# A hybrid attention trunk in fp32: value products as two 64-column halves in one bank, and sums over keys by additions on DVE and GpSimd

## The chip, the cores and the metric

The kernel runs on one core of a Trainium2 chip. The metric is the device time of one execution in microseconds (us). TensorE (PE) multiplies into PSUM, which has 8 banks of 512 fp32 columns per partition; weight loads (PEld) run beside it. VectorE (DVE), ScalarE (ACT) and GpSimd (POOL) compute, and the queue of SyncE (SP) starts most DMAs. Every engine works through its own instructions in order and waits on semaphores for the others.

## The reference, cut to what matters

The reference is a trunk of two layers over 128 context tokens and 1024 latent tokens. In each layer there are 12 attention heads of width 64 beside a Fourier mixer, then an output projection and a feed-forward block. Six heads are MLA (query and key width 96), six GQA (width 64). The latent queries attend to 128 cached context keys and to 1024 latent keys; the context queries only to the context.

```python
def one_block(qi):
    s = jnp.einsum('bqhgd,bkhd->bhgqk', qi, k, preferred_element_type=jnp.float32) * scale
    p = jax.nn.softmax(s, axis=-1)
    return jnp.einsum('bhgqk,bkhe->bqhge', p.astype(v.dtype), v)
```

The changed code computes the exponentials, their product with the values, and their sum over the keys; the division by that sum comes later, before the output projection.

## The kernel before, in words

**One head.** Scores are made transposed: keys on the partitions, queries along the columns. The keys are 10 tiles of 128 (tile 0 is the context, tiles 1 to 9 are read by the latent queries). A head is 19 steps: for each of two halves of 512 latent queries the nine key tiles, and one step for the context. In a step `scores` fills one bank (MLA: three fp32r products at lines 1782 to 1784, for the high and low parts of the operands; GQA: two, at 2056 and 2057), ACT takes the exponential into `p_t` (line 1211), and `products` multiplies it in fp32 with the values (line 2072). The values tile has 65 columns: 64 values and one column of ones, so that row 65 of the result is the sum over the keys. A product in fp32 is two matmul instructions in the trace. Scores are two steps ahead of products, in two banks.

**The next head's maximum.** Between these steps PE also computes `max_scores` of the next head (line 2095): eight tiles of 128 latent queries by 1152 keys, in three banks, and a ninth for the context. DVE reduces each tile to a column of `neg_max` (line 1606), and the next tile waits until the banks are read. Then `max_rows` turns the columns into a row with transposes against the identity (line 2104), and ACT copies that row into the operands of the next head (line 1229), where it enters the scores as one more contraction row. So the next head's scores start only after this copy.

**High and low parts.** `highs` on DVE rounds queries and keys to fp32r (lines 1597, 1599), GpSimd makes the remainders, the "lows" (lines 924, 928 for MLA; 937, 943 for GQA). The maximum of a GQA head needs the query low (`ga` holds high and low rows), that of an MLA head does not.

**Sums for a later modulation.** In layer 0 alone, heads (p, half) with p from 1 to 4 and (5, 0) carry one chunk each of a matrix-vector product for the next layers' modulation: nine chunks. DVE accumulates 16 operations into `ada_acc` (`ada_sums`, lines 1638 and 1640), and in the head after it PE turns the result (`ada_turn`, 8 small products in fp32, line 1823) and DVE adds a bias (`ada_add`, line 1615). The semaphore for the 16 operations is `late_mac`. I call the heads that hold such a turn turn heads: 8 with a maximum behind them and the last head of the layer.

**Order.** Nothing is scheduled at run time. The order of each engine is the order in which the code issues it; the heads p = 2 to 4 run in a loop with the same order.

## Time and profile before

| | |
|---|---|
| median of 3 runs (lowest to highest) | 3616.26 us (3615.49 to 3621.76) |
| profiled execution, span | 3619.6 us; no other time of it is given |
| PE busy / DVE / ACT / POOL | 95% / 48% / 20% / 22% |
| attention of layer 0, of layer 1 | about 400 to 822 us, about 2197 to 2602 us |
| mean granted TensorE clock | 0.967 of 2.4 GHz |

A row of the timeline reads: start, duration, engine, line, operation, output and inputs, shape, count; in brackets the idle time before it and what ended that. Matmuls are pipelined, so the start of the next one, not the duration, tells how long one holds PE. A row for several instructions gives the time from the first start to the last end.

### The profile page before, as it was taken

To read this page: it belongs to the slowest core of one execution; us is meant where nothing else is said; L and a number is where in the kernel's file an instruction comes from. 1 tells how busy PE (TensorE), PEld (TensorE's weight loads), DVE (VectorE), ACT (ScalarE), POOL (GpSimd) and SP (SyncE) were. 2 spreads that over 40 slices of the span, in tenths; PEclk is the share of its full clock that TensorE was granted. 3 is DMA by queue.
4 is the path that set the end of the run, shared out by engine and by line. 5 is a ranking of instruction groups with operands and counts; after the bars stand their busy time and mean duration, and the time that the engine had idled before them with its cause. 6 is when DMAs were issued, how large, how long until landed. Compare 5 with 4: busy or idle time off the path is not lost. (4 is left out here: it accounts for less than half of the span.)

```text
span 3619.6 us, 47533 instructions
## 1 busy us (share of the span) xinstructions
PE 3431.4 (95%) x17816; PEld 2962.2 (82%) x17816; DVE 1742.1 (48%) x2892; ACT 736.7 (20%) x1335; POOL 788.4 (22%) x430
## 2 busy tenths in 40 slices
PE   7898899998999999999989988999898999999998
PEld 5887555557889999999988875555588999999998
DVE  7436366653365555555564364333235343334433
ACT  4212333332210000000032133433413000000001
POOL 1311111121232232323122111111221323223220
PEclk9998899998999999999999998999999999999999
DMA  5434434222122222222213434212120111111111
GB/s 190 135 106 120 130 103 124 86 56 86 44 79 66 69 71 64 64 75 63 64 43 125 129 117 96 54 40 59 54 81 25 46 41 46 35 46 45 36 35 52
DMA packets 306210, 271.25 MB, mean 75 GB/s; under 512 B 65778, under 2 KB 268292, under 8 KB 306100
## 3 DMA queue, kind: packets, MB, share of 16 engines
q1 hardware_dynamic: 277248, 234.28, 22.3%
q10 hardware_dynamic: 28852, 35.49, 2.7%
q8 instruction: 71, 1.16, 0.1%
q14 instruction: 39, 0.32, 0.0%
HBM read 221.81 MB, written 48.02 MB: 75 GB/s over the span
## 5 line engine op out<-in xcount | busy, mean ns | idle before, releaser
L1782 PE MATMUL ps<-h_hi,w_hi 128*128 128x384 f32 (+1 forms) x3072 | 1063.7, 346 | 49.7 <-DVE h_lo L1389 32.0
L1783 PE MATMUL ps<-h_lo,w_hi 128*128 128x384 f32 (+1 forms) x3072 | 1041.3, 339 | 0.0
L1784 PE MATMUL ps<-h_hi,w_lo 128*128 128x384 f32 (+1 forms) x3072 | 1040.1, 339 | 0.0
L1782 PEld LDWEIGHTS ps<-h_hi,w_hi 128*128 128x128 f32 (+1 forms) x3072 | 580.7, 189 | 69.5 <-issue 30.4
L1783 PEld LDWEIGHTS ps<-h_lo,w_hi 128*128 128x128 f32 (+1 forms) x3072 | 580.9, 189 | 11.7 <-issue 1.3
L1784 PEld LDWEIGHTS ps<-h_hi,w_lo 128*128 128x128 f32 (+1 forms) x3072 | 580.3, 189 | 3.2
L1703 DVE SCALAR_TENSOR_TENSOR x<-ps,lmod,x 128x384 f32<-128x384 f32 (+2 forms) x768 | 369.5, 513 | 332.9 <-PE ps L1784 332.8
L1606 DVE TENSOR_REDUCE neg_max<-ps 128x1 f32<-128x1152 f32 (+1 forms) x216 | 266.8, 1239 | 274.4 <-PE ps L2095 265.0
L1741 DVE TENSOR_TENSOR wk<-ps,wk 128x384 f32<-128x384 f32 x132 | 73.6, 557 | 670.3 <-PE ps L1784 666.0
L1279 ACT ACTIVATE wk<-ps 128x384 f32<-128x384 f32 x132 | 64.7, 492 | 1479.6 <-PE ps L1784 1460.6
L1211 ACT ACTIVATE p_t<-ps 128x512 f32<-128x512 f32 (+1 forms) x456 | 264.5, 580 | 483.6 <-PE ps L1784 257.6
L1782 PE MATMUL ps<-act_hi,w_hi 128*128 128x384 f32 x1056 | 358.6, 340 | 0.0
L1784 PE MATMUL ps<-act_hi,w_lo 128*128 128x384 f32 x1056 | 356.5, 338 | 0.0
L975 POOL CAST w_hi<-w_stage 128x1024 fp32r<-128x1024 f32 x120 | 125.6, 1046 | 1054.2 <-PE ps L1784 890.0
L1783 PE MATMUL ps<-act_lo,w_hi 128*128 128x384 f32 x1056 | 355.1, 336 | 0.0
L977 POOL TENSOR_TENSOR w_lo<-w_stage,w_hi 128x1024 fp32r<-128x1024 f32 x120 | 288.5, 2404 | 9.6
L908 POOL CAST w_hi<-w_stage 128x1024 fp32r<-128x1024 f32 (+2 forms) x64 | 67.2, 1051 | 832.5 <-PE ps L1784 218.4
L2072 PE MATMUL ps<-p_t,mv 128*65 128x512 f32 (+1 forms) x456 | 229.2, 584 | 1.5 <-ACT p_t L1211 1.5
L2072 PE MATMUL ps<-p_t,gv 128*65 128x512 f32 (+1 forms) x456 | 225.5, 577 | 1.2 <-ACT p_t L1211 1.2
L1783 PEld LDWEIGHTS ps<-act_lo,w_hi 128*128 128x128 f32 x1056 | 198.9, 188 | 0.0
L1784 PEld LDWEIGHTS ps<-act_hi,w_lo 128*128 128x128 f32 x1056 | 198.6, 188 | 0.0
L1782 PEld LDWEIGHTS ps<-act_hi,w_hi 128*128 128x128 f32 x1056 | 198.3, 188 | 0.0
(257 smaller groups left out, 4161.3 us busy)
## 6 DMA issues: line engine op xcount, KB each, us to landing
w_stage<-in_w_ffn_gate SPq DMA_DIRECT2D x44, 512.0 KB, 3.8
w_stage<-in_w_ffn_up SPq DMA_DIRECT2D x44, 512.0 KB, 3.8
w_stage<-in_w_ffn_down SPq DMA_DIRECT2D x44, 512.0 KB, 3.3
f_buf<-in_w_ada SPq DMA_DIRECT2D x176, 128.0 KB, 2.1
ada_buf<-in_w_ada SPq DMA_DIRECT2D x36, 512.0 KB, 6.5
s_in<-ev_p ACTq DMA_DIRECT2D x66, 192.0 KB, 2.0
w_stage<-in_w_in SPq DMA_DIRECT2D x24, 512.0 KB, 3.8
ada_w<-in_w_ada SPq DMA_DIRECT2D x4, 2048.0 KB, 17.8
```

The costliest lines, as they stand in the source:

```text
L908: pool.tensor_copy(w_hi[:, s, 0:w], w_in_st[:, st, 0:w]).then_inc(unit_hi, 1)
L975: pool.tensor_copy(w_hi[:, s, :], w_in_st[:, st, :]).then_inc(unit_hi, 1)
L977: pool.tensor_tensor(w_lo[:, s, :], w_in_st[:, st, :], w_hi[:, s, :].bitcast(F32), ALU.subtract).then_inc(unit_split, 1)
L1211: nc.scalar.activation(p_t[:, (half * STEPS + i) % 2, 0:w], s_bank(half, i)[:, 0:w], ACT.Exp)\
L1279: nc.scalar.activation(wk[:, j % 2, :], ps[:, 2 * g, 0:GW], ACT.Silu).then_inc(silu_done, 1)
L1606: nc.vector.tensor_reduce(neg_max[:, t:t + 1], ps_flat[:, max_at:max_at + w], AX_X, ALU.max, negate=True).then_inc(max_done, 1)
L1703: ins = nc.vector.scalar_tensor_tensor(out=x[:, m, c0:c1], in0=ps[:, bank, c0 - g * GW:c1 - g * GW], scalar=lmod[:, gate + m, c:c + 1], in ...
L1741: nc.vector.tensor_tensor(wk[:, 2 + j % 2, :], ps[:, 2 * g + 1, 0:GW], wk[:, j % 2, :], ALU.mult)\
L1782: nc.tensor.matmul(out, wh, xh, start=first, stop=False)
L1783: nc.tensor.matmul(out, wh, xl, start=False, stop=False)
L1784: return nc.tensor.matmul(out, wl, xh, start=False, stop=last)
L2072: nc.tensor.matmul(ps[0:VD + 1, GROUP_BANK[j], 0:w], (gv if half else mv)[:, kt, 0:VD + 1], p_t[:, (half * STEPS + i) % 2, 0:w], start=(i ...
```

## The change

- The two halves of queries are taken together: a head is 10 steps (`STEPS`), one for the context and nine key tiles with 1024 queries each. Scores of a step fill a pair of banks, ACT takes one exponential of 1024 columns into one of six buffers.
- `values`: per key tile two fp32 products with 64 value columns, for the first 512 queries into partitions 0 to 63 of bank 4, for the second into partitions 64 to 127. They are issued in three groups of three key tiles; the third group of a head is issued in the next head. The context keeps a product with 65 columns (`values_ctx`).
- Without the column of ones, the sum over the keys is made by eight additions of 128x1024 into `p_acc`: key tiles 2, 3, 4, 8 and 9 on DVE, 5, 6 and 7 on GpSimd. Two products with ones (`pair_sums`) finish it in the next head, and ACT copies the result.
- `highs` moves from DVE to ACT. The maximum tiles become eight (the context goes beside the first), each as three products of 384 columns in three banks. DVE does 2 instead of 3 of 8 pairs of `ada_sums` ahead of the maxima, the other 6 behind them.
- The stores of values and of sums are separate, and several semaphores are merged; these have no place in the order below.

The order of PE across the border of two heads, in layer 0, MLA head (1, 0) to GQA head (1, 1), before; `ga,ka` are GQA scores, `p_t` exponentials, `mv` and `gv` the value tiles:

```order
L2072 MATMUL ps<-p_t,mv 65x128
L2056 MATMUL ps<-ga,ka 128x512
L2057 MATMUL ps<-gb,kb 128x512
L2072 MATMUL ps<-p_t,gv 65x512
L2056 MATMUL ps<-ga,ka 128x512
L2057 MATMUL ps<-gb,kb 128x512
L2072 MATMUL ps<-p_t,gv 65x512
L2056 MATMUL ps<-ga,ka 128x512
L2057 MATMUL ps<-gb,kb 128x512
L1823 MATMUL ps<-ones,ada_acc 128x2 x8
L2072 MATMUL ps<-p_t,gv 65x512
```

The same border in the change; `p_c`, `p_first` and `p_rest` hold exponentials:

```order
L2187 MATMUL ps<-p_c,gv 65x128
L2198 MATMUL ps<-p_first,mv 64x512 x2
L2198 MATMUL ps<-p_rest,mv 64x512 x4
L1940 MATMUL ps<-ones,ada_acc 128x2 x8
L2177 MATMUL ps<-ga,ka 128x512
L2178 MATMUL ps<-gb,kb 128x512
L2177 MATMUL ps<-ga,ka 128x512
```

The turn stood between two products of the new head; now it stands behind the last group of value products of the old head and ahead of the score pairs of key tiles 2 and 3.

The order of DVE at the same border, from the end of the maxima of one head to those of the next, before:

```order
L1640 SCALAR_TENSOR_TENSOR ada_acc<-ada_buf,silu_c,ada_acc 128x512 x10
L1597 CAST mq_hi<-qst_m 128x1152
L1599 CAST mk_hi<-kst_m 128x1280
L1615 TENSOR_TENSOR mod<-ps,b_ada_t 128x4 x2
L1638 TENSOR_SCALAR ada_acc<-ada_buf,silu_c 128x512 x2
L1640 SCALAR_TENSOR_TENSOR ada_acc<-ada_buf,silu_c,ada_acc 128x512 x4
L1606 TENSOR_REDUCE neg_max<-ps 128x1 x9
```

And in the change:

```order
L1747 SCALAR_TENSOR_TENSOR ada_acc<-ada_buf,silu_c,ada_acc 128x512 x12
L1714 TENSOR_TENSOR p_acc<-p_acc,p_rest 128x1024 x2
L1722 TENSOR_TENSOR mod<-ps,b_ada_t 128x4 x2
L1745 TENSOR_SCALAR ada_acc<-ada_buf,silu_c 128x512 x2
L1747 SCALAR_TENSOR_TENSOR ada_acc<-ada_buf,silu_c,ada_acc 128x512 x2
L1697 TENSOR_REDUCE neg_max<-ps 128x1
L1700 TENSOR_REDUCE neg_max<-ps 128x1
L1697 TENSOR_REDUCE neg_max<-ps 128x1
L1714 TENSOR_TENSOR p_acc<-p_rest 128x1024
```

Behind the maxima stand 12 operations of `ada_sums` instead of 10, then two additions; the bias and four operations of the next chunk come ahead of the first maximum, and an addition between maxima.

On POOL the two lows of a head are followed by the three additions of the head before it, which wait for the exponentials and for each other and for the additions on DVE.

The diff, cut to its core (PE's and DVE's turn, bias and sums are unchanged but for the bank):

```diff
-STEPS, MAX_TILES, GROUPS = 19, 9, 3
+STEPS, MAX_TILES = 10, 8
 NHEADS = 2 * HEADS
-GROUP_END = (9, 18, 19)
-GROUP_BANK = (6, 7, 2)
-MAX_AT, ROW_AT = 4, 14
-MAX_BASES = (3 * 512, 0)
+PAIRS, ADDS, VALUES = KT - 1, KT - 2, 2 * (KT - 1)
+PAIR_BUFS = 6
+POOL_ADDS = (5, 6, 7)
+OUT_BANK, MAX_BANK, MAX_W = 4, 5, 384
+MAX_BASES = (MAX_BANK, 0)
 CONSTS = 7
...
+def buf_of(half, i):
+    return (PAIRS * half + i - 1) % PAIR_BUFS
...
-    with pool.Fori(0, HEADS) as p:
-        lows_mla(l * NHEADS + 2 * p)
-        lows_gqa(l * NHEADS + 2 * p + 1)
+    def add_pair(y, half, i):
+        pool.wait_ge(exp_done, y * STEPS + i + 1)
+        pool.wait_ge(sum_add, y * ADDS + i - 2)
+        settle(pool)
+        pool.tensor_tensor(p_acc[:, half, :], p_acc[:, half, :], p_pair(half, i), ALU.add)\
+            .then_inc(sum_add, 1)
+    def adds(y, half):
+        pool.wait_ge(k_low, y + 2)
+        for i in POOL_ADDS:
+            add_pair(y, half, i)
+        pool.wait_ge(sum_add, y * ADDS + POOL_ADDS[-1] - 1)
+    def pair(p):
+        y = l * NHEADS + 2 * p
+        lows_gqa(y + 1)
+        adds(y, 0)
+        lows_mla(y + 2)
+        adds(y + 1, 1)
+    lows_mla(l * NHEADS)
+    with pool.Fori(0, HEADS - 1) as p:
+        pair(p)
...
+    def exp_pair(y, half, i, first):
         act.wait_ge(s_mm, y * STEPS + i + 1)
-        _, w, _ = step_of(i)
-        nc.scalar.activation(p_t[:, (half * STEPS + i) % 2, 0:w], s_bank(half, i)[:, 0:w], ACT.Exp)\
-            .then_inc(exp_done, 1)
...
+    def highs(y, p, mla, first):
+        loaded = (l * HEADS + p + 1) * 32
+        q, k, qh, kh = (qst_m, kst_m, mq_hi, mk_hi) if mla else (qst_g, kst_g, ga, ka)
+        act.wait_ge(qm_loaded if mla else qg_loaded, loaded)
+        if not first:
+            act.wait_ge(s_mm, (y - 1) * STEPS)
+        nc.scalar.activation(qh[:, :], q[:, :], ACT.Copy).then_inc(q_high, 1)
+        act.wait_ge(km_loaded if mla else kg_loaded, loaded)
+        nc.scalar.activation(kh[:, :], k[:, :], ACT.Copy).then_inc(k_high, 1)
...
-                    out_group(y - 1, l * HEADS + p - 1 + half, 1 - half, i + 1)
-                if i == 1 and not half:
-                    q_again(p)
-                if i == 10:
-                    out_group(y, l * HEADS + p, half, 0)
-                if i == ROW_AT + 2 and not (half and last):
-                    max_row(y + 1, half == 1)
+            opens, more = first and not half, not (half and last)
+            exp_ctx(y, opens)
+            exp_pair(y, half, 1, opens)
+            ctx_out(y, opens)
+            if not half:
+                q_again(p)
+            if more:
+                highs(y + 1, p + half, half == 1, opens)
+            if not opens:
+                out_pair(y - 1, l * HEADS + p - 1 + half, 1 - half)
+            exp_pair(y, half, 2, opens)
+            exp_pair(y, half, 3, opens)
+            if not opens:
+                sum_pair(y - 1)
+            for i in range(4, STEPS - 1):
+                exp_pair(y, half, i, opens)
...
+    def max_tile(y, t, first=False):
+        dve.wait_ge(max_mm, y * MAX_TILES + t + 1)
+        bank = MAX_BASES[t % 2 if first else 0]
+        ins = nc.vector.tensor_reduce(neg_max[:, t:t + 1], ps[:, bank:bank + 3, 0:MAX_W], AX_XY, ALU.max,
+                                      negate=True)
+        if t == 0:
+            ins = nc.vector.tensor_reduce(neg_max[:, MAX_TILES:MAX_TILES + 1],
+                                          ps[:, MAX_BANK, MAX_W:MAX_W + CTX], AX_X, ALU.max, negate=True)
+        ins.then_inc(max_done, 1)
+    def add_pair(y, half, i, first=False):
+        dve.wait_ge(exp_done, y * STEPS + i + 1)
+        if i == 2:
+            if not first:
+                dve.wait_ge(sum_mm, y - 1)
+            one = p_pair(half, 1)
         else:
-            dve.wait_ge(s_mm, (y - 1) * STEPS)
-        nc.vector.tensor_copy(qh[:, :], q[:, :]).then_inc(q_high, 1)
-        dve.wait_ge(km_loaded if mla else kg_loaded, loaded)
-        nc.vector.tensor_copy(kh[:, :], k[:, :]).then_inc(k_high, 1)
...
             y = l * NHEADS + 2 * p + half
-            more = not (half and last)
-            if more:
-                highs(y + 1, p + half, half == 1)
+            opens, more = first and not half, not (half and last)
+            for i in range(POOL_ADDS[-1] + 1, STEPS):
+                if not opens:
+                    add_pair(y - 1, 1 - half, i)
             ada_add(p - 1 + half, 1 - half)
-            ada_sums(p, half, 0, 3)
-            for t in range(MAX_TILES if more else 0):
-                max_tile(y + 1, t)
-            ada_sums(p, half, 3, DK)
+            ada_sums(p, half, 0, 2)
+            for t in range(MAX_TILES):
+                if more:
+                    max_tile(y + 1, t)
+                if t == 1:
+                    add_pair(y, half, 2, opens)
+                if t == 2:
+                    add_pair(y, half, 3)
+                if t == 5:
+                    add_pair(y, half, 4)
+            ada_sums(p, half, 2, DK)
     dve.wait_ge(ev_mm, l * EVJ + E_V)
...
-            ins = mm3(out, mk_hi[:, ks], mk_lo[:, ks], mq_hi[:, qs], mq_lo[:, qs], True, True)
-        else:
-            nc.tensor.matmul(out, ka[:, ks], ga[:, qs], start=True, stop=False)
-            ins = nc.tensor.matmul(out, kb[:, ks], gb[:, qs], start=False, stop=True)
+        if i == 2:
+            pe.wait_ge(ctx_done, y + 1)
+        ks = slice(i * P, (i + 1) * P)
+        for j in range(2 if i else 1):
+            qs = slice(CTX + 512 * j, CTX + 512 * (j + 1)) if i else slice(0, CTX)
+            out = s_pair(i)[:, 512 * j:512 * (j + 1)] if i else s_pair(0)[:, 0:CTX]
+            if mla:
+                ins = mm3(out, mk_hi[:, ks], mk_lo[:, ks], mq_hi[:, qs], mq_lo[:, qs], True, True)
+            else:
+                nc.tensor.matmul(out, ka[:, ks], ga[:, qs], start=True, stop=False)
+                ins = nc.tensor.matmul(out, kb[:, ks], gb[:, qs], start=False, stop=True)
         ins.then_inc(s_mm, 1)
...
+    def values(y, half, group, first=False):
+        v = gv if half else mv
+        if group == 0 and not first:
+            pe.wait_ge(sum_out, y)
+        for i in range(3 * group + 1, 3 * group + 4):
+            pe.wait_ge(exp_done, y * STEPS + i + 1)
+            for j in range(2):
+                nc.tensor.matmul(ps[VD * j:VD * (j + 1), OUT_BANK, :], v[:, i, 0:VD],
+                                 p_pair(half, i)[:, 512 * j:512 * (j + 1)], start=(i == 1),
+                                 stop=(i == PAIRS)).then_inc(pv_mm, 1)
+    def pair_sums(y, half):
+        pe.wait_ge(out_done, y + 1)
+        pe.wait_ge(sum_add, (y + 1) * ADDS)
+        for j in range(2):
+            ins = nc.tensor.matmul(ps[VD * j:VD * (j + 1), OUT_BANK, :], ones[:, 0:VD],
+                                   p_acc[:, half, 512 * j:512 * (j + 1)], start=True, stop=True)
+        ins.then_inc(sum_mm, 1)
...
-            qs = slice(CTX + t * P, CTX + (t + 1) * P)
-            for c0, w in ((0, 512), (512, 512), (1024, P)):
-                ins = nc.tensor.matmul(ps_flat[:, max_at + c0:max_at + c0 + w], q[:, qs],
-                                       k[:, CTX + c0:CTX + c0 + w], start=True, stop=True)
+        if t == 0:
+            nc.tensor.matmul(ps[:, MAX_BANK, MAX_W:MAX_W + CTX], q[:, 0:CTX], k[:, 0:CTX], start=True,
+                             stop=True)
+        qs = slice(CTX + t * P, CTX + (t + 1) * P)
+        for j in range(3):
+            ins = nc.tensor.matmul(ps[:, bank + j, 0:MAX_W], q[:, qs],
+                                   k[:, CTX + MAX_W * j:CTX + MAX_W * (j + 1)], start=True, stop=True)
         ins.then_inc(max_mm, 1)
...
             ada = has_late(l, *before)
-            more = not (half and last)
-            for i in range(STEPS):
-                products(y, p, half, i, first and not half)
-                if i + 2 < STEPS:
-                    scores(y, p, half, i + 2)
-                elif more:
-                    scores(y + 1, p + half, 1 - half, i + 2 - STEPS)
-                if ada and i == 1:
-                    ada_turn(*before)
-                if more and MAX_AT <= i < MAX_AT + MAX_TILES:
-                    max_scores(y + 1, 1 - half, i - MAX_AT, after_ada=late_n(*before) + 1 if ada else None)
-                if more and i == ROW_AT:
-                    max_rows(y + 1)
+            opens, more = first and not half, not (half and last)
+            def score(i):
+                scores(y, p, half, i, opens)
+            def most(t):
+                if more:
+                    max_scores(y + 1, 1 - half, t, after_ada=late_n(*before) + 1 if ada else None)
+            score(0)
+            score(1)
+            values_ctx(y, p, half, opens)
+            if not opens:
+                values(y - 1, 1 - half, 2)
+            if ada:
+                ada_turn(*before)
+            score(2)
+            score(3)
+            most(0)
+            if not opens:
+                pair_sums(y - 1, 1 - half)
+            most(1)
+            score(4)
+            most(2)
+            values(y, half, 0, opens)
+            most(3)
+            score(5)
+            most(4)
+            score(6)
+            most(5)
+            score(7)
+            most(6)
+            score(8)
+            most(7)
+            values(y, half, 1)
+            if more:
+                max_rows(y + 1)
+            score(9)
     for t in range(MAX_TILES):
         max_scores(l * NHEADS, 0, t, first=True)
     max_rows(l * NHEADS)
-    for i in range(2):
-        scores(l * NHEADS, 0, 0, i, first=True)
     pair(0, first=True)
     pair(1)
     with pe.Fori(2, 5) as p:
         pair(p)
     pair(5, last=True)
+    values(l * NHEADS + NHEADS - 1, 1, 2)
+    pair_sums(l * NHEADS + NHEADS - 1, 1)
```

## Rows read from the trace of the kernel before

**Rows 1.** The page of the profile: busy time and share of the span, by engine.
```profile
PE 3431.4 (95%) x17816; PEld 2962.2 (82%) x17816; DVE 1742.1 (48%) x2892; ACT 736.7 (20%) x1335; POOL 788.4 (22%) x430
```

**Rows 2.** Timeline, ACT: the copy of the row of maxima, at six head borders.
```profile
540.91 1.12 ACT L1229 ACTIVATE mq_hi<-ps 32x1152 fp32r<-32x1152 f32 x1 [0.45 <-PE ps L2104]
577.42 1.13 ACT L1229 ACTIVATE gb<-ps 64x1152 fp32r<-64x1152 f32 x1 [0.39 <-PE ps L2104]
612.48 1.12 ACT L1229 ACTIVATE mq_hi<-ps 32x1152 fp32r<-32x1152 f32 x1 [0.44 <-PE ps L2104]
...
2301.88 1.13 ACT L1229 ACTIVATE gb<-ps 64x1152 fp32r<-64x1152 f32 x1 [0.39 <-PE ps L2104]
2335.07 1.12 ACT L1229 ACTIVATE mq_hi<-ps 32x1152 fp32r<-32x1152 f32 x1 [0.45 <-PE ps L2104]
2369.82 1.13 ACT L1229 ACTIVATE gb<-ps 64x1152 fp32r<-64x1152 f32 x1 [0.39 <-PE ps L2104]
```

**Rows 3.** Chain of waits, start of layer 1's attention: start, length, what; from one step.
```profile
2211.30 0.23 PE ps L1782
...
2211.99 0.51 PE ps L2095 x3
2212.51 0.86 PE ps L2072 x2
```

**Rows 4.** Timeline, PE and DVE: maximum tiles, their reduction, and the transposes.
```profile
504.80 1.15 PE L2104 MATMUL ps<-ident,neg_max 128*128 128x128 f32 x9
...
521.19 0.79 PE L2095 MATMUL ps<-mk_hi,mq_hi 128*128 128x512 f32 x3
...
522.02 1.36 DVE L1606 TENSOR_REDUCE neg_max<-ps 128x1 f32<-128x1152 f32 x1 [0.88 <-PE ps L2095]
```

**Rows 5.** PE and its weight loads around products of two 64-column halves (L2152).
```profile
845.89 0.34 PE L1784 MATMUL ps<-h_hi,w_lo 128*128 128x384 f32 x1
846.16 2.48 PE L2152 MATMUL ps<-sums,ident 108*64 108x128 f32 x36
848.57 0.44 PE L1782 MATMUL ps<-h_hi,w_hi 128*128 128x384 f32 x1
...
L2152 PEld LDWEIGHTS ps<-sums,ident x432: 132/137/232, 828.1 to 2647.9; 108*64 108x64 f32 x144
```

**Rows 6.** Groups of instructions in layer 0's attention: ACT, then POOL; busy us, mean ns.
```profile
L1211 ACT ACTIVATE p_t<-ps 128x512 f32<-128x512 f32 x216 | 128.9, 597 | 244.0 <-PE ps L1784 129.2 <-PE ps L2057 114.1
L1234 ACT ACTIVATE gb<-qst_g 64x1152 fp32r<-64x1152 f32 x6 | 7.0, 1162 | 0.0
L1211 ACT ACTIVATE p_t<-ps 128x128 f32<-128x128 f32 x12 | 3.3, 278 | 5.9 <-PE ps L1784 3.3 <-PE ps L2057 2.6
...
L937 POOL TENSOR_TENSOR ga<-qst_g,ga 64x1152 fp32r<-64x1152 f32 x6 | 18.4, 3064 | 158.4 <-DVE ga L1597 158.4
L910 POOL TENSOR_TENSOR w_lo<-w_stage,w_hi 128x1024 fp32r<-128x1024 f32 x3 | 7.1, 2367 | 0.2
```

**Rows 7.** Timeline, DVE: an operation with two SBUF inputs, POOL idle.
```profile
2098.54 1.36 DVE L1476 TENSOR_TENSOR cq_lo<-r_out,cq_hi 128x1152 fp32r<-128x1152 f32 x1
```

**Rows 8.** Timeline, POOL and DVE: the same DVE operation beside POOL's and alone.
```profile
478.06 3.18 POOL L943 TENSOR_TENSOR kb<-kst_g,ka 64x1280 fp32r<-64x1280 f32 x1 [0.27 <-POOL ga L937]
478.50 3.29 DVE L1640 SCALAR_TENSOR_TENSOR ada_acc<-ada_buf,silu_c,ada_acc 128x512 f32<-128x512 f32 x1
...
502.12 7.21 DVE L1640 SCALAR_TENSOR_TENSOR ada_acc<-ada_buf,silu_c,ada_acc 128x512 f32<-128x512 f32 x10
```

**Rows 9.** Timeline, PE: the turn of one chunk.
```profile
513.36 1.84 PE L1823 MATMUL ps<-ones,ada_acc 128*128 128x2 f32 x16
```

**Rows 10.** Windows: us, PE busy (instructions), granted clock, DMA share, GB/s.
```profile
868.70:872.00 3.30, 0.08 (x2) 1.00 0.58 164
872.00:875.40 3.40, 3.20 (x10) 0.50 0.01 2
```

More of the change, by code:

```diff
@@ new lines, in exp_pair @@
+                def exp_pair(y, half, i, first):
+                    act.wait_ge(s_mm, y * STEPS + i + 1)
+                    if i > PAIR_BUFS:
+                        act.wait_ge(pv_mm, y * VALUES + 2 * (i - PAIR_BUFS))
+                        act.wait_ge(sum_add, y * ADDS + max(1, i - PAIR_BUFS - 1))
+                    elif not first:
+                        act.wait_ge(pv_mm, (y - 1) * VALUES + 2 * (i + PAIRS - PAIR_BUFS))
+                        act.wait_ge(sum_add, (y - 1) * ADDS + i + PAIRS - PAIR_BUFS - 1)
+                    nc.scalar.activation(p_pair(half, i), s_pair(i), ACT.Exp).then_inc(exp_done, 1)
@@ new lines, in ctx_out, with out_pair @@
+                def ctx_out(y, first):
+                    act.wait_ge(pvc_mm, y + 1)
+                    if not first or l:
+                        act.wait_ge(ctx_stored, y * 32)
+                    nc.scalar.activation(o_c[0:VD + 1, :], ps[0:VD + 1, 1, 0:CTX], ACT.Copy).then_inc(ctx_done, 1)
+                def out_pair(y, uses, half):
+                    act.wait_ge(pv_mm, (y + 1) * VALUES)
+                    act.wait_ge(out_stored[half], uses * 32)
+                    nc.scalar.activation(o_n[:, half, :], ps[:, OUT_BANK, :], ACT.Copy).then_inc(out_done, 1)
@@ new lines, in sum_pair @@
+                def sum_pair(y):
+                    act.wait_ge(sum_mm, y + 1)
+                    act.wait_ge(sum_stored, y * 32)
+                    nc.scalar.activation(sum_n[:, :], ps[:, OUT_BANK, :], ACT.Copy).then_inc(sum_out, 1)
+                def highs(y, p, mla, first):
[7 more added lines that the diff above has]
+                    nc.scalar.activation(kh[:, :], k[:, :], ACT.Copy).then_inc(k_high, 1)
@@ new lines, in max_tile @@
+                    if t == 0:
[5 more added lines that the diff above has]
+                    if i == 2:
+                        if not first:
+                            dve.wait_ge(sum_mm, y - 1)
+                        one = p_pair(half, 1)
+                    else:
+                        dve.wait_ge(sum_add, y * ADDS + i - 2)
+                        one = p_acc[:, half, :]
+                    nc.vector.tensor_tensor(p_acc[:, half, :], one, p_pair(half, i), ALU.add).then_inc(sum_add, 1)
@@ L1660, in _ @@
                 nc.vector.memset(kst_m[96:97, :], 1.0).then_inc(att_const, 1)
[L1661 removed]
+                first_highs()
                 dve.wait_ge(ev_mm, (l + 1) * EVJ)
@@ L1669, in _ @@
                 nc.vector.memset(kb[64:65, :].bitcast(F32), 1.0).then_inc(att_const, 1)
-                pair(0)
+                pair(0, first=True)
                 pair(1)
@@ L1674, in _ @@
                 pair(5, last=True)
+                for i in range(POOL_ADDS[-1] + 1, STEPS):
+                    add_pair(l * NHEADS + NHEADS - 1, 1, i)
                 dve.wait_ge(sums_loaded, (l + 1) * 16)
@@ new lines, in scores, with values_ctx @@
+                    ins.then_inc(s_mm, 1)
+                def values_ctx(y, p, half, first):
+                    pe.wait_ge(exp_done, y * STEPS + 1)
+                    pe.wait_ge(vg_loaded if half else vm_loaded, (l * HEADS + p + 1) * 16)
+                    if first:
+                        pe.wait_ge(att_const, (l + 1) * CONSTS)
+                    nc.tensor.matmul(ps[0:VD + 1, 1, 0:CTX], (gv if half else mv)[:, 0, 0:VD + 1], p_c[:, :], start=True,
+                                     stop=True).then_inc(pvc_mm, 1)
@@ L2134, in _ @@
                 max_rows(l * NHEADS)
-                for i in range(2):
-                    scores(l * NHEADS, 0, 0, i, first=True)
                 pair(0, first=True)
```

224 lines of the change are left out of this document (110 added, 114 removed).

## The prediction

> **What bounds the kernel now.** I read the page first: PE is busy 95% of the span, the other engines half of it or less [rows 1]. The change is inside attention alone, so the next view was the timeline of ACT at the borders of heads, where it copies the row of maxima (I call such a start a border). Borders are 33.2 us apart over a GQA head and 34.75 us over an MLA head in layer 1, and 35.1 and 36.5 us in layer 0 where a turn lies in the head [rows 2]. Then the chain of waits and the timeline inside a head. Outside the maxima PE alone sets the pace: 0.23 us for one score product of 512 columns, 0.86 us for one value product in fp32 [rows 3]. During the eight maximum tiles a ring of PE and DVE sets it: 0.79 us for the tile's products until their end, 1.36 us for its reduction and two small gaps, 2.24 us from one reduction's start to the next, with DVE idle for 0.88 us of it [rows 4].
>
> **What the change takes off PE.** A value product in fp32 holds PE 0.86 us for 512 queries; two halves of 64 columns could share that time. The trace shows such halves already, at L2152: 36 matmul instructions are 18 fp32 products of 128 columns. They start 0.27 us after the last full-width product (845.89 to 846.16, of which 0.17 is that product's own streaming) and the next full-width one starts 2.41 us after them [rows 5], 0.134 per product. One product alone would need 0.86 x 128/512 = 0.215 us, 3.9 us for 18 [rows 3]. So halves run two at a time. Both halves there read the same moving tile, here they read different ones; I take the same speed. A group of three key tiles is then 3 x 0.86 = 2.6 us, plus the way into and out of halves: of the 2.68 us between the two full-width starts, nine pairs of 0.215 and the 0.17 leave 0.57; it holds other gaps too, and I take 0.35 (bounds 0.2 and 0.57). That is 2.9 us. Eighteen products of 0.86 became nine: 7.7 us a head less of PE work, and 0.9 us for the two products with ones more.
>
> The Trainium skill speaks against this in "TensorE: Matmul & The Clock Gate", Part 3: a weight load overlaps a running matmul only where the two use different row groups, and halves of columns use the same. By it each group of twelve instructions would carry twelve loads of 0.137 us in the open, 1.6 us more. The trace does not agree: a load takes 0.137 us [rows 5], and an instruction with its load passes every 0.067 us.
>
> **What a head costs then, layer 1.** PE no longer sets the pace, the ring does, so I add up the path from border to border. Durations: the exponential of 1024 columns, which the trace lacks, from 597 ns for 512 and 278 ns for 128: 1.02 us (bounds: 0.97, twice 0.49 between starts if that is all it costs, and 1.19, twice the row); a rounding of queries on ACT 1.16 us; a low of queries on POOL 3.06 us; an addition of 1024 on POOL 2.37 us [rows 6]. An addition on DVE with two SBUF inputs: 1.36 us for 1152 columns, so about 1.2 us [rows 7].
> - *Border to first maximum tile, GQA head.* The last score pair of the MLA head ends at 1.2 (six products of 0.23), its exponential starts at 1.4 and ends at 2.4; the score pair of tile 1 waits for it and ends at 3.4; context product 0.2; third group of values to 6.5; two score pairs of 0.92: 8.4.
> - *MLA head.* Copy of the row 1.1, exponential to 2.2, score pair (1.38) to 3.5, its exponential to 4.8, context copy 0.28, a copy of queries 1.16, then the rounding of queries to about 7.3 and the low of queries on POOL to 10.3, for which the first maximum of the following GQA head waits. PE itself would be there at 9.4.
> - *First to eighth maximum tile.* Seven intervals: 2.24 four times; 2.55 for the first (0.3 for the context's part); 0.51 + 2.9 = 3.4 for the third, where the first group of values stands; 2.55 for the last, where an addition of 1.2 exceeds DVE's gap of 0.88. The two other additions fall into the third. Sum 17.5.
> - *Eighth tile to border.* 0.51 + 2.9 + 1.15 for the transposes [rows 4]: 4.6.
>
> A GQA head is 8.4 + 17.5 + 4.6 = 30.5 (33.2 before), an MLA head 32.4 (34.75). I take 2.7 and 2.4 less. Layer 1 has five GQA and six MLA heads with maxima: 5 x 2.7 + 6 x 2.4 = 28 us less. The last head has shorter products but ends in a longer tail (third group, copy, products with ones, copy): taken as 0, bounds 3 either way. The additions of tiles 8 and 9 and POOL's three are done 5 us after the border, PE's products with ones come at 9 or later: covered in this layer.
>
> **Layer 0, where DVE is also needed for the sums.** One operation of `ada_sums` alone is 0.72 us (ten in 7.21). Issued 0.44 us into a 3.18 us subtraction on POOL, it took 3.29 us and ended 0.56 us after POOL's end [rows 8]: a DVE operation with two SBUF inputs waits out the POOL instruction, it does not share. The reduction reads PSUM and keeps its 1.36.
> Count from the start of the eighth maximum tile. Its reduction ends at 2.2; the 12 operations of `ada_sums` behind it start then. POOL's additions of tiles 5 to 7 start when DVE's fourth tile is added, 1.4 before zero, and run to about 6.5 (3 x 2.37, gaps). Two of the 12 operations are held by them, to 7.1. Six or seven more run at 0.72 until the lows of the next head start, 6 to 7 us after the border, at 10.6 (GQA head) or 11.8 (MLA head). The lows last 6 us, two instructions, each holding one operation; the rest follow. The sums end at 19.5, 14.9 after the border. PE stands at the turn from 6.5 on, since the turn waits for all 16 operations and is ahead of two score pairs: 8 us idle.
> From there: turn 1.8 [rows 9], two score pairs (0.92 or 1.38 each) to 18.5 (GQA) or 19.5 (MLA). DVE meanwhile adds tiles 8 and 9, the bias, and four operations, and can reduce at 19.9, which costs the GQA head 0.5 more. Then 17.5 and 4.6: 41.1 and 41.6.
> The idle time has a price of its own. After 3.42 us without a product the granted clock was 0.50, the lower of the two levels (1.2 GHz), for the next 3.4 us of full work [rows 10]. Here 8 us pass, so the scores and first tiles run at 1.2 GHz; I take 2 us a head (bounds 0 and 6: scores and tiles of one ring or of most of them at double time).
> So 43.1 against 35.1 and 43.6 against 36.5: 8.0 and 7.1 more. Four of each: 60 us. The last head of the layer waits 3 us for its turn (no lows there): 3. Three heads without a turn: 7.5 less. Layer 0: 56 us more.
>
> **Sum.** 56 - 28 = 28 us on a span of 3619.6: 3647.6. That execution's span lies 3.3 us above the median of the runs, so 3644, rounded to 3643.
>
> **The rivals.**
> - *DVE is not in the way:* POOL's additions leave it alone, the sums end at 10.8, before PE comes to the turn. Then layer 0's turn heads are 32 to 33 us, 3 less than before, and both layers save some 60 us: 3555. For it: the rows show POOL's subtractions, not an addition onto itself. Against: all inputs lie in SBUF all the same.
> - *The sums end before the lows:* DVE is held by the additions alone, the sums end at 14.5, 9.9 after the border, and PE idles 3 us. Then 9.9 + 1.8 + 1.84 or 2.76 + 22.1 is 35.6 and 36.6, within 0.5 of before; with 1 us each for the clock, 3 for the last head and 7.5 less, layer 0 is some 6 up, and layer 1 decides: 3594. It needs POOL's lows 3 us later than I put them.
> - *The halves do not run together* when their moving tiles differ: 2.6 us more a group, 7.7 a head where no stall hides it. Over 24 heads, less some 25 under the turn's wait, 160 us more: about 3800. Nothing in the trace says so but that both halves of L2152 read one tile.
> - *Loads in the open:* the mechanism weighed above, 1.6 us for each of three groups, 115 us over 24 heads, less 15 hidden by the turn: about 3740. The rows speak against it.
>
> **How the numbers follow.** Forecast 0.58; no hold 0.18; sums ahead of the lows 0.14; the halves 0.06 and the loads 0.04. The two sums I set against each other are of one size: an error of 1 us in all heads moves the result by 22, the clock's bounds by -16 and +32. The forecast's own range is 3605 to 3685. Ten in a hundred reach above the range (halves, loads), nine lie below it (half of the no-hold case): 3556 to 3692. A measurement of this kernel tells 0.2%, 7 us, from no change. Faster: the 0.18, nearly all of the 0.14, a little of the forecast: 0.34. Same: 0.08. Slower: 0.58.
>
> **What would show it.** In the profile after: pairs of value products 0.43 us apart (halves right); borders near 30.5 and 32.4 us in layer 1 and 43 in layer 0's turn heads; the idle time of PE ahead of the turn, put down to DVE's accumulation, some 8 us each; rows of that accumulation of 2 us and more; a granted clock below 1 in layer 0's attention. If layer 0's turn heads are shorter than before, the hold is wrong; if layer 1 is not faster, the path through ACT and POOL to the first maximum is.

## The result, and the profile after

The changed kernel takes 3659.86 us (median of 4 runs, 3654.97 to 3662.9) against 3617.56 for the kernel before on the same chip: a ratio of 1.0111, 95% interval 1.0098 to 1.0124. Forecast were 3643 us, in a range from 3556 to 3692, and slower. The profiled executions differ by less than the medians do, 3653.2 against 3619.6 us of span, 33.6 us; what follows explains this difference.

Measured between ACT's copies of the row of maxima and, for the last head, the reciprocal of the sums, attention of layer 0 went from 426.6 to 491.1 us (+64.5) and attention of layer 1 from 410.4 to 379.5 (-30.9). The parts before, between and behind differ by 1.3 us at most, and by nothing in sum. So the change does both things that the prediction said: it makes attention faster where nothing else needs DVE, and slower where the modulation's sums lie.

PE works less, DVE and POOL more [rows 1]. The page, busy time and share by engine:

```profile
PE 3339.7 (91%) x17912; PEld 2944.6 (81%) x17912; DVE 1910.5 (52%) x2968; ACT 752.5 (21%) x1163; POOL 960.9 (26%) x502
```

The borders of heads answer to [rows 2]. Timeline of ACT, first three in layer 0 (an MLA head, then a GQA head, both with a turn), then three in layer 1 (a GQA head, then an MLA head); columns: start us, duration us, engine, line, operation, tiles, and the idle time before with what ended it:

```profile
541.38 1.13 ACT L1316 ACTIVATE mq_hi<-ps 32x1152 fp32r<-32x1152 f32 x1 [4.23 <-PE ps L2238]
586.37 1.13 ACT L1316 ACTIVATE gb<-ps 64x1152 fp32r<-64x1152 f32 x1 [3.70 <-PE ps L2238]
630.23 1.13 ACT L1316 ACTIVATE mq_hi<-ps 32x1152 fp32r<-32x1152 f32 x1 [4.23 <-PE ps L2238]
...
2293.04 1.13 ACT L1316 ACTIVATE gb<-ps 64x1152 fp32r<-64x1152 f32 x1 [3.82 <-PE ps L2238]
2323.52 1.13 ACT L1316 ACTIVATE mq_hi<-ps 32x1152 fp32r<-32x1152 f32 x1 [4.36 <-PE ps L2238]
2355.87 1.13 ACT L1316 ACTIVATE gb<-ps 64x1152 fp32r<-64x1152 f32 x1 [3.70 <-PE ps L2238]
```

The differences of the starts: 45.0 us for the MLA head with a turn and 43.9 for the GQA head, 30.5 and 32.4 in layer 1.

Why layer 0 is longer is seen inside the GQA head at 586.37. DVE first, then POOL, from the eighth maximum tile on:

```profile
582.52 1.36 DVE L1697 TENSOR_REDUCE neg_max<-ps 128x1 f32<-128x1152 f32 x1 [0.88 <-PE ps L2229]
583.79 17.12 DVE L1747 SCALAR_TENSOR_TENSOR ada_acc<-ada_buf,silu_c,ada_acc 128x512 f32<-128x512 f32 x12
600.83 2.48 DVE L1714 TENSOR_TENSOR p_acc<-p_acc,p_rest 128x1024 f32<-128x1024 f32 x2
604.87 0.31 DVE L1722 TENSOR_TENSOR mod<-ps,b_ada_t 128x4 f32 x2 [1.56 <-PE ps L1940]
...
609.08 1.36 DVE L1697 TENSOR_REDUCE neg_max<-ps 128x1 f32<-128x1152 f32 x1 [1.66 <-PE ps L2229]
```

```profile
583.12 2.35 POOL L978 TENSOR_TENSOR p_acc<-p_acc,p_rest 128x1024 f32<-128x1024 f32 x1 [0.18 <-POOL p_acc L978]
585.65 2.62 POOL L978 TENSOR_TENSOR p_acc<-p_acc,p_first 128x1024 f32<-128x1024 f32 x1 [0.18 <-POOL p_acc L978]
592.87 2.76 POOL L951 TENSOR_TENSOR mq_lo<-qst_m,mq_hi 128x1152 fp32r<-128x1152 f32 x1 [4.61 <-ACT mq_hi L1306]
595.60 3.32 POOL L955 TENSOR_TENSOR mk_lo<-kst_m,mk_hi 128x1280 fp32r<-128x1280 f32 x1
```

The 12 accumulations, 0.72 us each alone [rows 8], stand over 17.12 us, with POOL's two last additions and both lows beside them. They end 14.5 us after the border. PE's rows of the same stretch:

```profile
591.32 1.89 PE L2198 MATMUL ps<-p_rest,mv 128*64 128x512 f32 x8
601.06 3.54 PE L1940 MATMUL ps<-ones,ada_acc 128*128 128x2 f32 x16 [7.85 <-DVE ada_acc L1747]
604.46 0.77 PE L2177 MATMUL ps<-ga,ka 128*128 128x512 f32 x1
605.04 0.63 PE L2178 MATMUL ps<-gb,kb 128*128 128x512 f32 x1
605.46 0.63 PE L2177 MATMUL ps<-ga,ka 128*128 128x512 f32 x1
...
611.55 0.39 PE L2178 MATMUL ps<-gb,kb 128*128 128x512 f32 x1
611.78 0.39 PE L2177 MATMUL ps<-ga,ka 128*128 128x512 f32 x1
...
613.64 2.79 PE L2198 MATMUL ps<-p_rest,gv 128*64 128x512 f32 x12
616.37 0.79 PE L2229 MATMUL ps<-mk_hi,mq_hi 128*128 128x384 f32 x3
```

PE waits 7.85 us for the sums. Then the turn's products take 3.54 us where they took 1.84 [rows 9], and score products start 0.42 us apart instead of 0.23. A group of six value products (12 instructions) takes 2.73 us, from 613.64 to 616.37: 0.455 per product, where one alone took 0.86 [rows 3]. The windows of PE's clock, from 598 and from 609; columns: us, busy time (instructions) of PE, PEld, DVE, ACT and POOL, granted clock, DMA share, GB/s:

```profile
598.00:609.00 11.00, 7.94 (x30) 6.95 (x30) 7.75 (x11) 1.61 (x2) 0.92 (x1) 0.53 0.63 205
609.00:620.00 11.00, 9.32 (x41) 4.99 (x40) 8.38 (x8) 3.09 (x4) 0.00 (x0) 1.00 0.53 129
```

In windows of 1 us the granted clock is at the lower of the two levels (1.2 GHz) from about 598.2, inside the idle time, to about 608.5: some 10 us, of which 7.4 lie behind the start of the turn. Then it is full again. From the first tile of the next maxima at 608.13 to the border at 630.23 are 22.1 us, as forecast (17.5 + 4.6): what the head lost, it lost before that tile.

### The profile page after: what moved, and what is told of

The parts are those of the page before. It is cut to its first block and busy times, and to the rows that moved or that the text cites. A ratio compares the mean times of both kernels' runs of the same rounds, so it can differ in the third digit from the quotient of the medians.

```text
span 3653.2 us, 48240 instructions
## 1 busy us (share of the span) xinstructions
PE 3339.7 (91%) x17912; PEld 2944.6 (81%) x17912; DVE 1910.5 (52%) x2968; ACT 752.5 (21%) x1163; POOL 960.9 (26%) x502
## 5 line engine op out<-in xcount | busy, mean ns | idle before, releaser
L1899 PE MATMUL ps<-h_hi,w_hi 128*128 128x384 f32 (+1 forms) x3072 | 1063.7, 346 | 47.7 <-DVE h_lo L1485 30.5
L1697 DVE TENSOR_REDUCE neg_max<-ps 128x1 f32<-128x1152 f32 x192 | 259.8, 1356 | 212.9 <-PE ps L2229 212.9
L978 POOL TENSOR_TENSOR p_acc<-p_acc,p_rest 128x1024 f32<-128x1024 f32 x60 | 143.1, 2385 | 428.4 <-DVE p_acc L1714 245.6
L1278 ACT ACTIVATE p_rest<-ps 128x1024 f32<-128x1024 f32 x180 | 183.5, 1026 | 346.9 <-PE ps L1901 175.3
L937 POOL TENSOR_TENSOR w_lo<-w_stage,w_hi 128x1024 fp32r<-128x1024 f32 (+2 forms) x72 | 168.1, 2337 | 124.0 <-DVE w_hi L1539 118.9
## 6 DMA issues: line engine op xcount, KB each, us to landing
ada_w<-in_w_ada SPq DMA_DIRECT2D x4, 2048.0 KB, 17.5
```

The source lines that it names most:

```text
L937: pool.tensor_tensor(w_lo[:, s, 0:w], w_in_st[:, st, 0:w], w_hi[:, s, 0:w].bitcast(F32), ALU.subtract).then_inc(unit_split, 1)
L978: pool.tensor_tensor(p_acc[:, half, :], p_acc[:, half, :], p_pair(half, i), ALU.add)\
L1278: nc.scalar.activation(p_pair(half, i), s_pair(i), ACT.Exp).then_inc(exp_done, 1)
L1697: ins = nc.vector.tensor_reduce(neg_max[:, t:t + 1], ps[:, bank:bank + 3, 0:MAX_W], AX_XY, ALU.max, negate=True)
L1899: nc.tensor.matmul(out, wh, xh, start=first, stop=False)
```

## Experiments

The theory: a DVE operation with two SBUF inputs waits out the POOL instruction that is running; the sums are thus held twice by the additions and twice by the lows, and PE waits for them. The main rival: DVE simply has too much work in a head with a turn. The table has the mean length of the four GQA and four MLA heads with a turn (differences of the borders' starts), both attentions, and the time; of runs with a range it is the median, else one execution.

| kernel | GQA, turn | MLA, turn | layer 0 | layer 1 | us |
|---|---|---|---|---|---|
| before | 35.0 | 36.5 | 426.6 | 410.4 | 3617.56 |
| after | 43.9 | 44.9 | 491.1 | 379.5 | 3659.86 |
| e1 POOL's additions short | 37.9 | 37.8 | 430.9 | 379.1 | 3595.63 |
| e2 POOL's lows short | 37.7 | 39.0 | 440.6 | 376.1 | 3604.82 |
| e3 both short | 32.6 | 33.4 | 392.3 | 375.6 | 3549.34 |
| e4 sums short | 34.5 | 35.4 | 409.5 | 379.4 | 3575.48 |
| e5 filler ahead of the turn | 40.9 | 42.1 | 469.0 | 380.9 | 3637.41 |
| e6 halves in the same columns | 42.3 | 43.1 | 496.2 | 457.7 | 3738.19 |
| e7 all additions on DVE | 39.9 | 40.1 | 450.9 | 383.0 | 3615.29 |
| e8 lows beside the maxima | 32.9 | 39.0 | 419.3 | 380.0 | 3586.83 |
| e9 the same, mended | 32.9 | 34.1 | 399.9 | 381.7 | 3566.47 |

**e1: POOL's additions short.**

```
-pool.tensor_tensor(p_acc[:, half, :], p_acc[:, half, :], p_pair(half, i), ALU.add)
+pool.tensor_tensor(p_acc[:, half, 0:8], p_acc[:, half, 0:8], p_pair(half, i)[:, 0:8], ALU.add)
```

> GpSimd's three additions of a head work on 8 columns instead of 1024 (the other columns of tiles 5 to 7 are left out of the sums). Theory of the prediction (each GpSimd instruction holds one DVE operation with two SBUF inputs until its end): the 12 operations of the modulation's sum behind the maxima are no longer held by the additions, take 8.7 us and end about 6 us after the border, ahead of the lows; what the lows then hold are DVE's additions of tiles 8 and 9, which stand ahead of the next maxima. A GQA head with a turn falls from 43.9 to about 37, an MLA head from 44.9 to 36 to 38; PE's wait ahead of the turn goes from 8 us to under 1. Layer 1 stays at 30.5 and 32.4. Rival (DVE simply has too much work in a head with a turn, GpSimd is not in its way): 43.9 and 44.9 stay within 1 us.

Measured 37.9 and 37.8: within a microsecond of the theory, 6 to 7 us off the rival. No wait ahead of the turn is left in the list of waits.

**e2: POOL's lows short**, from the third head of each layer on.

```
-pool.tensor_tensor(mq_lo[:, :], qst_m[:, :], mq_hi[:, :].bitcast(F32), ALU.subtract)
+pool.tensor_tensor(mq_lo[:, 0:8], qst_m[:, 0:8], mq_hi[:, 0:8].bitcast(F32), ALU.subtract)
...
```

> GpSimd's two subtractions that make the lows of a head work on 8 columns from the fourth head of a layer on (the rest keeps older values). Theory of the prediction: two of the 12 operations are still held by the additions, the rest run free; the sums end about 9.6 us after the border instead of 14.5, and a GQA head with a turn falls from 43.9 to about 36. In layer 1 the MLA head loses its wait for the lows of the queries, 32.4 to 31.5, and the GQA head stays at 30.5. Rival (too much work on DVE): turn heads stay within 1 us. Rival (the lows are no part of the MLA head's path in layer 1): 32.4 stays.

Measured 37.7 and 39.0, longer than the 36 expected; the direction and layer 1 (31.6 for the MLA head) came out. What I left out is the clock. The list of waits of after and then of e2, PE's waits for the sums (us in total, times, longest us):

```profile
PE ps L1940 <- DVE ada_acc L1747: 65.7, 9, 7.9
```

```profile
PE ps L1943 <- DVE ada_acc L1750: 26.7, 9, 3.3
```

In the MLA head that begins at 532.8, 2.9 us of idle time are still followed by a low clock: score products 0.43 us apart behind the turn, and 0.91 of the full clock over the whole head.

**e3: both short** (the two edits above).

> Both of the two edits: GpSimd's additions and its lows on 8 columns. Theory of the prediction: nothing holds DVE, the sums end 6 us after the border, before PE comes to the turn, so no idle time and no fall of the clock: GQA heads with a turn 32.6 to 33.4, MLA heads 33 to 34, granted clock 1.00 in them; then layer 0 falls by about 95 us of 491. Rival (too much work on DVE): within 1 us of 43.9 and 44.9, or at least above 41.

Measured 32.6 and 33.4. The borders in the timeline of ACT, and the windows of two heads (columns as above):

```profile
560.95 1.13 ACT L1319 ACTIVATE gb<-ps 64x1152 fp32r<-64x1152 f32 x1 [3.70 <-PE ps L2241]
593.55 1.13 ACT L1319 ACTIVATE mq_hi<-ps 32x1152 fp32r<-32x1152 f32 x1 [4.23 <-PE ps L2241]
626.94 1.13 ACT L1319 ACTIVATE gb<-ps 64x1152 fp32r<-64x1152 f32 x1 [3.69 <-PE ps L2241]
```

```profile
541.00:574.00 33.00, 30.42 (x143) 18.41 (x143) 27.86 (x34) 14.42 (x17) 2.26 (x5) 1.00 0.42 114
574.00:607.00 33.00, 29.15 (x137) 17.40 (x137) 27.21 (x31) 14.51 (x17) 1.71 (x5) 1.00 0.40 117
```

DVE does the same operations as after, and the heads are 11 us shorter, at full clock. So it is not the amount of DVE's work: the rival falls. The whole kernel comes to 3549 us, near the 3555 worked out for the case that DVE is not held. (e3 also has the lows ready earlier, which e2 puts at 0.8 us for an MLA head of layer 1.)

**e4: sums short.**

```
-scalar_tensor_tensor(out=acc, in0=wt, scalar=s, in1=acc, ...)
+scalar_tensor_tensor(out=acc[:, 0:8], in0=wt[:, 0:8], scalar=s, in1=acc[:, 0:8], ...)
```

> The accumulations of the modulation's sums on DVE work on 8 columns of 512, except the first product of each sum (the rest of the sum is left out); GpSimd does all its work. Theory of the prediction: the hold by GpSimd costs little without long DVE work beside it: the sums end some 5 us after the eighth maximum tile, PE does not wait at the turn, and the turn heads are 32 to 34.5 us. It takes both, the sums and GpSimd's work, to make the wait. Rival (the 8 us come from the turn's place or from GpSimd's lows that PE itself needs): 41 or more.

Measured 34.5 and 35.4, at the upper end and above. The rest is the hold itself, on the four operations ahead of the next maxima. DVE, then POOL, in an MLA head, where PE then waits 2.1 us for the first reduction:

```profile
542.26 1.65 DVE L1745 TENSOR_SCALAR ada_acc<-ada_buf,silu_c 128x512 f32<-128x512 f32 x2
543.95 2.90 DVE L1747 SCALAR_TENSOR_TENSOR ada_acc<-ada_buf,silu_c,ada_acc 128x8 f32<-128x8 f32 x2
```

```profile
540.58 2.65 POOL L964 TENSOR_TENSOR ga<-qst_g,ga 64x1152 fp32r<-64x1152 f32 x1 [5.99 <-ACT ga L1306]
543.51 3.17 POOL L970 TENSOR_TENSOR kb<-kst_g,ka 64x1280 fp32r<-64x1280 f32 x1 [0.27 <-POOL ga L964]
```

Two operations on 8 columns, 0.22 us each at the median of the run, take 2.90 us and end 0.17 us after POOL's subtraction. Even an operation this short waits for the end of the instruction.

**e5: PE kept busy ahead of the turn.**

```
+qf, kf = (ga, ka) if half else (mq_hi, mk_hi)
+for _ in range(32):
+    nc.tensor.matmul(ps[:, 7, :], kf[:, 0:P], qf[:, CTX:CTX + 512], start=True, stop=True)
 ada_turn(*before)
```

> While PE waits ahead of the turn for the sums, it works off 32 extra score-like products of 512 columns into a free bank (7.4 us at full clock, read by nobody). Question: what the fall of the clock costs by itself, which the prediction took as 2 us a head. By the trace of the changed kernel (turn 3.4 us instead of 1.84, score products 0.43 instead of 0.23 until 7 to 9 us after the turn's start, and DVE idle 1.7 and 2.9 us ahead of the first reduction) it is 2.7 us in a GQA head and about 4 in an MLA head: with the filler the granted clock is near 1.00, the heads with a turn are 41.2 and 40.9, and the sum of layer 0 falls by some 28 us. If the clock costs what the prediction took: 2 us a head, 18 us. Rival (the extra products delay the turn, since PE is not really idle, or the low clock lies beside DVE's work and costs nothing): within 0.5 us of 43.9 and 44.9.

Measured 40.9 and 42.1, 2.9 us a head less on average; PE's waits for the sums are down to 0.5 us and less. Layer 0 became 22.1 us shorter, not 28: the last head grew by 2.5, since its wait of 3.3 us is shorter than the filler, and two of the four MLA heads kept a low clock behind the turn. Windows of after and then of e5, MLA head and GQA head:

```profile
541.00:586.00 45.00, 35.29 (x149) 22.51 (x148) 35.96 (x33) 15.04 (x17) 13.34 (x6) 0.85 0.32 89
586.00:630.00 44.00, 31.82 (x137) 19.77 (x135) 36.21 (x34) 13.99 (x16) 13.61 (x6) 0.88 0.29 84
```

```profile
541.00:586.00 45.00, 42.57 (x190) 27.37 (x190) 38.17 (x36) 16.19 (x20) 13.54 (x5) 0.96 0.32 89
586.00:630.00 44.00, 39.67 (x177) 24.46 (x174) 38.38 (x37) 16.34 (x20) 13.50 (x6) 0.96 0.29 84
```

The clock is not quite full in e5, so 2.9 us is a lower bound of what its fall costs a head, and more than the 2 I took. The same instructions show it directly: from the start of the turn to the next head's first maximum tile PE takes 6.97 us in a GQA head and 8.4 in an MLA head of the changed kernel, and 3.7 and 4.63 in the heads of e5 at full clock (three GQA, two MLA): 3.3 and 3.7 us.

**e6: both halves in the same columns.**

```
-ps[VD * j:VD * (j + 1), OUT_BANK, :]
+ps[VD * (j if i == 1 else 0):VD * (j if i == 1 else 0) + VD, OUT_BANK, :]
...
```

> Both halves of the value products are written to the same 64 columns of PE (from the second key tile on; the outputs of the two halves run together, so they are wrong), so that no two of them lie in different columns. Theory of the prediction: the halves share PE's time only because they use different columns; here they follow each other at 0.43 us per pair's half more, the second and third group of a head take 5.2 us instead of 2.7 and the first 4.3, and layer 1's heads grow from 30.5 to about 37.4 (GQA) and from 32.4 to 38.4 (MLA), layer 1 by 70 us; turn heads of layer 0 by only 1 to 4 us, since the third group lies inside the wait. Rival (the halves' speed has nothing to do with the columns, the moving data or the loads set it): no change, 30.5 and 32.4.

Layer 1's heads are 37.5 and 38.4, as expected. The products of two key tiles (8 instructions) on PE in layer 1, after and then e6:

```profile
2320.41 1.89 PE L2198 MATMUL ps<-p_rest,gv 128*64 128x512 f32 x8
```

```profile
2310.09 3.60 PE L2198 MATMUL ps<-p_rest,mv 128*64 128x512 f32 x8
```

Twice the time with nothing changed but the columns: the halves share PE because they lie in different columns (and, with these, in different partitions of the bank; the two go together). I missed on the turn heads: they did not grow, they fell by 1.7. With the second group of values longer, the border and so POOL's lows come some 2.5 us later against the sums, and the list of waits has none of PE for the sums any more. In the MLA head at 553.66 the sums end 7.0 us after the border and the lows begin at 7.6: the rival "the sums end before the lows" in a run of its own.

**e7: all additions on DVE**, tile 5 behind the seventh maximum tile, 6 to 9 behind the sums.

```
+if t == 6:
+    add_pair(y, half, 5)
-for i in range(POOL_ADDS[-1] + 1, STEPS):
+for i in range(6, STEPS):
...
```

> All eight additions of a head on DVE (tile 5 after the seventh maximum tile, tiles 6 to 9 behind the modulation's sum), none on GpSimd. Theory of the prediction: the sums are free of the additions and end 6.6 us after the border, as in the run with short additions, but now four additions stand ahead of the next maxima, and the lows hold two of them: the first reduction of the next head starts some 19 us after the border, and the turn heads stay at 40 to 41.5. Layer 1 has room for them ahead of the lows: 30.5 to 31 and 32.4. In all 3610 to 3635. Rival (GpSimd's additions alone were the trouble): turn heads 33 to 35, in all 3560.

Measured 39.9 and 40.1, 3615.29 in all. The sums are early, as in e1, but now the maxima are late; PE's wait for DVE's bias ahead of the first maximum tile:

```profile
PE ps L2205 <- DVE mod L1700: 41.6, 8, 5.7
```

DVE's four additions ahead of that bias take 9.91 us beside the two lows (from 540.44), where one alone takes 1.22: the lows hold the additions as they held the accumulations.

**e8: lows beside the maxima** (layer 0 only). DVE's reductions read PSUM and keep their 1.36 us [rows 4] beside POOL: in the changed kernel the one at 580.29 takes 1.35 us, nearly all of it inside POOL's addition from 580.55 to 582.94. So POOL's work goes there.

```
 def lows_mla(y, late=False):
     pool.wait_ge(q_high, y + 1)
+    if late:
+        pool.wait_ge(max_mm, y * MAX_TILES + 1)
...
     pool.wait_ge(k_high, y + 1)            # keys' lows of a GQA head
+    if l == 0:
+        pool.wait_ge(max_mm, y * MAX_TILES + 1)
...
-if t == 1:
+if t == (1 if l else 2):
     add_pair(y, half, 2, opens)
...
-if t == 5:
+if t == (5 if l else 3):
     add_pair(y, half, 4)
...
```

> A version meant to beat both. In layer 0 only: GpSimd's lows that the maxima don't need (both of an MLA head, the keys' of a GQA head) wait until the first maximum tile of that head is in PSUM, so that they run beside DVE's reductions, which read PSUM and are not held; DVE's additions of tiles 2 to 4 come after maximum tiles 3, 3 and 4 (counted from 1) instead of 2, 3 and 6, so that GpSimd's additions of tiles 5 to 7 begin earlier and end about when the sums begin; and the bias of the turn goes ahead of the addition of tile 9 in MLA heads. Theory of the prediction: sums end 6.3 us after the border, no wait at the turn, turn heads 33.8 (GQA head) and 35.7 (MLA head, where the lows of the queries still hold one operation), layer 0 some 80 us shorter, 3565 to 3585 us in all, 1.2% under the kernel before. Rival (the operations held by the lows only move into the maxima's ring and lengthen that by as much): turn heads 38 or more, 3610 or more.

3586.83 us (3582.21 to 3590.29), just above the 3585 expected at most; ratio to before 0.9906, interval 0.9889 to 0.9922. GQA heads are 32.9, even below the 33.8 worked out; MLA heads 39.0 instead of 35.7. There the keys' lows began too early, while DVE stood before two more accumulations (DVE, then POOL):

```profile
615.12 4.04 DVE L1751 SCALAR_TENSOR_TENSOR ada_acc<-ada_buf,silu_c,ada_acc 128x512 f32<-128x512 f32 x2
```

```profile
615.40 3.21 POOL L974 TENSOR_TENSOR kb<-kst_g,ka 64x1280 fp32r<-64x1280 f32 x1 [2.19 <-PE ps L2236]
```

**e9: the same, mended.** The keys' lows wait for the first reduction, and two operations of the next sum fill DVE's idle time ahead of the bias.

```
-        pool.wait_ge(max_mm, y * MAX_TILES + 1)     # keys' lows of a GQA head
+        pool.wait_ge(max_done, y * MAX_TILES + 1)
 if i == STEPS - 1 and l == 0 and not half:
+    ada_sums(p, 0, 0, 1)
     ada_add(p - 1, 1)
...
-ada_sums(p, half, 0, 2)
+ada_sums(p, half, 0 if half else 1, 2)
```

> The version before with its MLA heads mended (there two operations of the modulation's sum were held 2 us by the keys' lows, which began with the first maximum tile's products while DVE still stood before its reduction; the ring began 3.5 us late and PE's clock fell). Now the keys' lows of a GQA head wait for the end of the first reduction, and the first two operations of the next sum, which read one SBUF tile and were not held, go into DVE's idle time ahead of the bias. Theory: the ring of MLA heads begins 3.5 us earlier and runs at full clock, MLA heads with a turn fall from 39.1 to 34.1, GQA heads stay at 32.9; 3563 to 3572 us, 1.4% under the kernel before. Rival (the lows hold as much wherever they lie): 39 stays, 3587.

3566.47 us (3564.17 to 3569.26), ratio to before 0.9851, interval 0.9835 to 0.9868: the fastest of all kernels here that compute everything. MLA heads are 34.1, as worked out. Two borders (ACT), the sums and the maxima of the GQA head between them (DVE), and the lows beside those maxima (POOL):

```profile
565.29 1.13 ACT L1320 ACTIVATE gb<-ps 64x1152 fp32r<-64x1152 f32 x1 [3.54 <-PE ps L2246]
598.21 1.12 ACT L1320 ACTIVATE mq_hi<-ps 32x1152 fp32r<-32x1152 f32 x1 [4.07 <-PE ps L2246]
```

```profile
562.72 8.66 DVE L1751 SCALAR_TENSOR_TENSOR ada_acc<-ada_buf,silu_c,ada_acc 128x512 f32<-128x512 f32 x12
...
576.74 1.35 DVE L1701 TENSOR_REDUCE neg_max<-ps 128x1 f32<-128x1152 f32 x1
578.01 0.28 DVE L1704 TENSOR_REDUCE neg_max<-ps 128x1 f32<-128x128 f32 x1
579.17 1.36 DVE L1701 TENSOR_REDUCE neg_max<-ps 128x1 f32<-128x1152 f32 x1 [0.89 <-PE ps L2237]
```

```profile
576.79 2.64 POOL L953 TENSOR_TENSOR mq_lo<-qst_m,mq_hi 128x1152 fp32r<-128x1152 f32 x1 [14.26 <-PE ps L2237]
579.39 2.91 POOL L957 TENSOR_TENSOR mk_lo<-kst_m,mk_hi 128x1280 fp32r<-128x1280 f32 x1
```

The same 12 accumulations take 8.66 us instead of 17.12, and the reductions have 1.35 us with both lows beside them. e8 and e9 move several things at once (the lows, DVE's additions and with them POOL's, the bias); no run shows what each move gives by itself.

## Why the prediction was right, step by step

- *Halves two at a time, 2.9 us a group of three key tiles:* right, 2.73 us; e6 shows that the columns do it. The third rival (no sharing) is what e6 builds, at 3738 us rather than some 3800, and not what the changed kernel does. Nor do loads lie in the open: the rule of the Trainium skill weighed in the prediction ("TensorE: Matmul & The Clock Gate", Part 3) would have made the group 1.6 us longer than six products, and the trace has it at 2.73.
- *A layer 1 head by the path through ACT, POOL and the ring, 30.5 and 32.4:* measured 30.5 and 32.4, and not by luck: the three parts of the GQA head at 2293.04 are 8.5, 17.2 and 4.7 us, against 8.4, 17.5 and 4.6. In e2, with the lows short, the MLA head loses 0.8 us (31.6), so the lows of the queries do stand in its path; the prediction had PE 0.9 ahead of them. Layer 1 became 30.9 us shorter, 28 were forecast: its first head gained 4.3 instead of 2.4 (37.4 to 33.1), and its last, taken as unchanged with bounds of 3, gained 1.4.
- *DVE held by POOL, two operations by the additions and two by the lows, sums 14.9 us after the border:* measured 14.5, and e1, e2 and e3 take the two parts away one by one and together: 6.0, 6.2 and 11.3 us a GQA head. The parts add to 12.2, not 11.3; this overlap was not taken apart. The condition "two SBUF inputs" is too narrow: in the kernel before, one TENSOR_SCALAR of 128x512 with a single SBUF tile, 0.49 us at the median of that run, was issued 0.47 us into POOL's 3.07 us subtraction at 474.72, took 2.88 us and ended 0.28 us after it. The first rival (no hold) is what e3 builds, with its 3549 us. The Trainium skill's page "SBUF — State Buffer", section "SBUF: two separate sides", says the same of the hold: GpSimd and a DVE operation with two SBUF inputs, or one in a two-port mode, lock each other out of a shared port for a whole instruction. The trace agrees, with 17.12 us for 12 operations that take 8.66 in e9; in which mode the TENSOR_SCALAR ran, no run here shows.
- *8 us of idle PE ahead of the turn, 3 in the last head:* 7.7 to 7.9 us in the eight heads, 3.3 in the last; 65.7 in all.
- *The clock, 2 us a head (bounds 0 and 6):* this is the term that was sized too small. By e5 it is 3.3 us in a GQA head and 3.7 in an MLA head. The row used for it [rows 10] shows 3.4 us of work at the lower level; here 7.4 us of work pass at it in the GQA head at 586.37 (about 8 in the MLA head at 541.38), and the turn, which the forecast put at 1.8 us, takes 3.4 of them. In MLA heads, whose two score pairs are half as long again, it costs more: they came out 1.3 us above the forecast, GQA heads 0.8.
- *Sum:* +56 and -28 forecast, +64.5 and -30.9 measured; 28 against 33.6 us of span. By the medians it is 42.3: the profiled span of before already lies 2.0 us above the median of its runs, that of after 6.7 below (its run, 3654.97, is the fastest of the four). So of the 17 us between the forecast of 3643 and the median of 3659.86, 5.6 are errors of the sum over the heads (layer 0 came out 8.5 us longer than forecast, layer 1 2.9 shorter); most of the rest is where the two profiled executions lie among the runs. What makes runs of one kernel differ by some 8 us is not settled. (The forecast's last step, 3644 "rounded to 3643", is a slip of 1 us.)
